# Delta rule with unnormed q and k: the norms as row factors

**Trace summary.** How to read it: one execution, slowest core, us unless ns; L and a number is a source line. 1 busy time by engine, 2 the same in 40 slices (tenths; PEclk the granted TensorE clock), 3 DMA queues, 4 the chain that set the end, 5 groups by cost and what they waited for, 6 DMA issues and landing times. The chain is left out here.

```text
span 3539.3 us, 48206 instructions
## 1 busy us (share of the span) xinstructions
PE 3218.3 (91%) x16244; PEld 2679.7 (76%) x16244; DVE 1689.5 (48%) x2776; ACT 1131.5 (32%) x2514; POOL 1037.2 (29%) x863
## 2 busy tenths in 40 slices
PE   7999987779999689796997999989999799999798
PEld 5888864568888577685875888878888588888576
DVE  3652004346666555554567554585555433333433
ACT  2111014334444355454224333343333311111321
POOL 2222212033333176652006333363333100000222
PEclk9999998989999899998998999999999899999899
DMA  3212124311111311102553322212222533333433
GB/s 137 77 71 83 71 97 129 118 54 48 45 52 28 84 57 43 53 21 94 176 168 137 123 78 89 79 64 89 78 82 65 190 101 97 97 93 98 161 120 105
DMA packets 263069, 323.20 MB, mean 91 GB/s; under 512 B 15152, under 2 KB 205616, under 8 KB 258480
## 3 DMA queue, kind: packets, MB, share of 16 engines
q1 hardware_dynamic: 211544, 239.09, 21.2%
q0 software_dynamic: 18144, 66.07, 5.2%
q10 hardware_dynamic: 33280, 16.78, 1.7%
HBM read 209.68 MB, written 112.20 MB: 91 GB/s over the span
## 5 line engine op out<-in xcount | busy, mean ns | idle before, releaser
L1942 PE MATMUL ff_bank<-ff_x_hi,ff_w_lo 128*128 128x512 f32 x1240 | 489.1, 394 | 34.3 <-DVE ff_w_lo L2122 19.7
L1943 PE MATMUL ff_bank<-ff_x_lo,ff_w_hi 128*128 128x512 f32 x1240 | 488.0, 394 | 0.0
L1944 PE MATMUL ff_bank<-ff_x_hi,ff_w_hi 128*128 128x512 f32 x1240 | 487.6, 393 | 0.0
L1925 POOL TENSOR_TENSOR ff_w_sum<-ff_w_raw 128x512 f32<-128x512 f32 x210 | 294.3, 1411 | 504.3 <-DVE ff_w_lo L2122 443.3
L1942 PEld LDWEIGHTS ff_bank<-ff_x_hi,ff_w_lo 128*128 128x128 f32 x1240 | 236.0, 190 | 86.7 <-DVE ff_w_lo L2122 22.8
L2322 PE MATMUL fd_acc<-fd_w_hi,fd_a_lo 128*128 128x512 f32 x704 | 278.0, 395 | 25.4 <-DVE fd_a_lo L2306 25.4
L176 PE MATMUL in_h_ps<-in_x_hi,in_w_lo 128*128 128x512 f32 x704 | 276.8, 393 | 25.5 <-POOL in_w_lo L153 25.5
L177 PE MATMUL in_h_ps<-in_x_lo,in_w_hi 128*128 128x512 f32 x704 | 276.2, 392 | 0.0
L178 PE MATMUL in_h_ps<-in_x_hi,in_w_hi 128*128 128x512 f32 x704 | 276.2, 392 | 0.0
L2324 PE MATMUL fd_acc<-fd_w_hi,fd_a_hi 128*128 128x512 f32 x704 | 275.8, 392 | 0.0
L2323 PE MATMUL fd_acc<-fd_w_lo,fd_a_hi 128*128 128x512 f32 x704 | 275.8, 392 | 0.0
(11 more groups left out here) (368 smaller groups left out, 6858.4 us busy)
## 6 DMA issues: line engine op xcount, KB each, us to landing
ff_w_raw<-w_gate_up SPq DMA_DIRECT2D x44, 1024.0 KB, 5.2
scratch_hT<-in_out SPq DMA_DIRECT2D x22, 1024.0 KB, 3.8
fd_a_raw<-scratch_hid SPq DMA_DIRECT2D x176, 128.0 KB, 2.1
dr_qkv<-scratch_hT SPq DMA_DIRECT2D x16, 768.0 KB, 5.0
in_w_raw<-w_in POOLq DMA_DIRECT2D x22, 512.0 KB, 3.8
scratch_hid<-ff_first SPq DMA_DIRECT2D x44, 256.0 KB, 2.3
scratch_hid<-ff_second SPq DMA_DIRECT2D x44, 256.0 KB, 2.3
in_x_raw<-xT SPq DMA_DIRECT2D x8, 1024.0 KB, 4.8
```

Source lines behind the costliest of these rows:

```text
L1925: pool.tensor_tensor(w_sum[:, SUM_SLOT[m]], w_raw[:, b, one], w_raw[:, b, two], op).then_inc(w_sum_done, 1)
L1942: pe.matmul(acc, w_lo[:, wm, ws], x_hi[:, xm, k], start=first_mm, stop=False, skip_group_check=skip)
L1943: pe.matmul(acc, w_hi[:, wm, ws], x_lo[:, xm, k], start=False, stop=False, skip_group_check=skip)
L1944: return pe.matmul(acc, w_hi[:, wm, ws], x_hi[:, xm, k], start=False, stop=last_mm, skip_group_check=skip)
```

**Timings so far.**

| what | value |
|---|---|
| time, median of 3 (lowest to highest) | 3541.81 us (3540.32 to 3545.2) |
| the profiled execution: time, span | 3540.79 us, 3539.3 us |
| TensorE busy, share of the span | 91% |
| VectorE, ScalarE, GpSimd busy | 48%, 32%, 29% |
| delta rule, 800 to 1140 us of the span: TensorE, VectorE, ScalarE, GpSimd busy | 336.23, 218.94, 159.01, 118.53 of 340 us |
| granted clock of TensorE in that stretch | 1.00 |
| granted clock of TensorE among the first tiles, 752 to 756 us | 0.50 |

**Task.**

```python
def l2_norm(x):
    xf = x.astype(jnp.float32)
    return xf * lax.rsqrt(jnp.sum(xf * xf, -1, keepdims=True) + RMS_EPS)
...
    q = l2_norm(q.reshape(B, S, GDN_HEADS, GDN_DK))
    k = l2_norm(k.reshape(B, S, GDN_HEADS, GDN_DK))
...
    # gated_delta_rule, by chunks of 64 rows
    k_beta = k * beta[..., None]
    lower = jnp.where(tri_strict, jnp.einsum('nbhid,nbhjd->nbhij', k_beta, k) * decay, 0.0)
    rhs = jnp.concatenate([v * beta[..., None], k_beta * jnp.exp(g)[..., None]], -1)
    sol = lax.linalg.triangular_solve(lower + jnp.eye(CHUNK, dtype=f32), rhs,
                                      left_side=True, lower=True, unit_diagonal=True)
    u, w = sol[..., :DV], sol[..., DV:]
    attn = jnp.where(tri_incl, jnp.einsum('nbhid,nbhjd->nbhij', q, k) * decay, 0.0)
    q_dec = q * jnp.exp(g)[..., None]
    k_dec = k * jnp.exp(g_last[..., None] - g)[..., None]

    def step(state, xs):
        q_c, k_c, u_c, w_c, attn_c, gl = xs
        v_new = u_c - jnp.einsum('bhck,bhkv->bhcv', w_c, state)
        o = jnp.einsum('bhck,bhkv->bhcv', q_c, state) + jnp.einsum('bhij,bhjv->bhiv', attn_c, v_new)
        state = state * jnp.exp(gl)[..., None, None] + jnp.einsum('bhck,bhcv->bhkv', k_c, v_new)
        return state, o
...
    o_gdn = rms_norm(o_gdn, gdn_norm_g) * jax.nn.silu(z...)
```

**Modification.** The norms are no longer applied to q and k. The grams are taken from q and k as they were loaded; the system's rows take `rn_k * rn_k * beta`, v takes `rn_k * beta`, the k of `w` takes `rn_k * rn_k * beta * exp(g)`, and o takes `rn_q / sqrt(128)` in its norm. The turns back, their copies and the scaling of q and k go; `kdec` and `kbg` move from GpSimd to VectorE; q's gram goes to the bank b3; the load of a tile waits for the grams and `qdT` of the one before in its buffer. Declarations, the counts of other semaphores and the order in the prologue are left out below.

```diff
 # SyncE
                     sp.wait_ge(turned_done, t + 4)
+                    sp.wait_ge(gram_done, t + 4)
+                    sp.wait_ge(qd_done, t + 4)
                     load(t + 4, b)
 # GpSimd
                 pool.tensor_tensor(dec[:, 0], dif[:], each(below[:]), ALU.mult).then_inc(masked, 1)
+                pool.tensor_tensor(dec[:, 1], dif[:], each(upto[:]), ALU.mult).then_inc(masked, 1)
                 pool.wait_ge(masked, 3 * t + 1)
-                pool.tensor_tensor(dec[:, 0], dec[:, 0], heads(cur[:, b, BETA]), ALU.mult).then_inc(masked, 1)
-                pool.tensor_tensor(dec[:, 1], dif[:], each(upto[:]), ALU.mult).then_inc(masked, 1)
+                pool.wait_ge(made_done, 3 * t + 3)
+                pool.tensor_tensor(dec[:, 0], dec[:, 0], heads(made[:, 2]), ALU.mult).then_inc(masked, 1)
 
             def products(t, b):
-                pool.wait_ge(scaled, 2 * t + 1)
-                for g in range(2):
-                    reached(pool, wu_done[g], t - 1)
-                pool.tensor_tensor(kbg[:, b], qk_n[:, HEADS:], heads(cur[:, b, BETA_G]), ALU.mult).then_inc(kbg_done, 1)
+                pool.wait_ge(eg_done, t + 1)
+                pool.wait_ge(loaded[b], 8 * (t - b) + 16)
                 reached(pool, o_done, 2 * t - 2)
-                pool.tensor_tensor(kdec[:, b], qk_n[:, HEADS:], heads(cur[:, b, K_DEC]), ALU.mult).then_inc(kdec_done, 1)
-                pool.wait_ge(back_copied, 2 * t + 2)
-                pool.wait_ge(eg_done, t + 1)
-                pool.tensor_tensor(qdT[:, b], qk_nT[:, 0:HEADS], eg[:, b], ALU.mult).then_inc(qd_done, 1)
+                pool.tensor_tensor(qdT[:, b], qkv[:, b, 0:HEADS], eg[:, b], ALU.mult).then_inc(qd_done, 1)
 # TensorE
-            def p_back(t, b):
-                pe.wait_ge(scaled, 2 * t + 2)
-                transposes(b0, qk_n, 0, HEADS)
-                transposes(b1, qk_n, HEADS, HEADS).then_inc(back_done, 1)
-
             def p_gram(t, b):
-                pe.wait_ge(back_copied, 2 * t + 2)
+                pe.wait_ge(ssq_done, t + 1)
                 for h in range(HEADS):
-                    pe.matmul(b0[:, h], qk_nT[:, HEADS + h], qk_nT[:, HEADS + h], start=True, stop=True)
+                    pe.matmul(b0[:, h], qkv[:, b, HEADS + h], qkv[:, b, HEADS + h], start=True, stop=True)
+                pe.wait_ge(eg_done, t + 1)
+                pe.wait_ge(dif_done, t + 1)
                 for h in range(HEADS):
-                    last = pe.matmul(b1[:, h], qk_nT[:, HEADS + h], qk_nT[:, h], start=True, stop=True)
+                    last = pe.matmul(b3[:, h], qkv[:, b, HEADS + h], qkv[:, b, h], start=True, stop=True)
                 last.then_inc(gram_done, 1)
 ...
                 if has_advance:
                     a_update(t, b, 1)
-                if has_first:
-                    p_back(m, b)
                 s_y(n, c, 2)
 # ScalarE
             def p_scale_v(t, b):
...
+                act.wait_ge(made_done, 3 * t + 3)
                 for h in range(HEADS):
-                    last = act.activation(vb[:, b, h], b2[:, h], ACT.Copy, scale=cur[:, b, BETA, h:h + 1])
+                    last = act.activation(vb[:, b, h], b2[:, h], ACT.Copy, scale=made[:, 1, h:h + 1])
                 last.then_inc(vb_done, 1)
-
-            def p_copy_back(t, b):
-                act.wait_ge(back_done, t + 1)
-                act.wait_ge(qd_done, t + 1)
-                act.activation(qk_nT[:, 0:HEADS], b0[:], ACT.Copy, scale=float(P) ** -0.5).then_inc(back_copied, 1)
-                act.activation(qk_nT[:, HEADS:], b1[:], ACT.Copy).then_inc(back_copied, 1)
...
                     p_decays(m, b)
+                s_copy_t(n, 2)
+                if has_first:
                     p_scale_v(m, b)
-                s_copy_t(n, 2)
                 if has_advance:
                     a_squares(t, b)
-                if has_first:
-                    p_copy_back(m, b)
 # VectorE
-            def p_scale(t, b):
-                dve.wait_ge(kdec_done, t + 1)
-                dve.tensor_tensor(qk_n[:, HEADS:], b1[:], heads(rn[:, 3, HEADS:]), ALU.mult).then_inc(scaled, 1)
-                dve.tensor_tensor(qk_n[:, 0:HEADS], b0[:], heads(rn[:, 3, 0:HEADS]), ALU.mult).then_inc(scaled, 1)
+            def p_factors(t, b):
+                rk = rn[:, 3, HEADS:]
+                reached(dve, vb_done, t)
+                reached(dve, masked, 3 * t)
+                dve.tensor_tensor(made[:, 0], rk, rk, ALU.mult).then_inc(made_done, 1)
+                dve.tensor_tensor(made[:, 1], rk, cur[:, b, BETA], ALU.mult).then_inc(made_done, 1)
+                dve.wait_ge(made_done, 3 * t + 2)
+                dve.tensor_tensor(made[:, 2:4], cur[:, b, BETA:BETA_G + 1:BETA_G - BETA],
+                                  made[:, 0].unsqueeze(1).broadcast_to([P, 2, HEADS]), ALU.mult).then_inc(made_done, 1)
+
+            def p_kdec(t, b):
+                dve.wait_ge(ssq_done, t + 1)
+                dve.wait_ge(cur_done, t + 1)
+                reached(dve, o_done, 2 * t - 2)
+                dve.tensor_tensor(kdec[:, b], b1[:], heads(cur[:, b, K_DEC]), ALU.mult).then_inc(kdec_done, 1)
+
+            def p_kbg(t, b):
+                dve.wait_ge(made_done, 3 * t + 3)
+                for g in range(2):
+                    reached(dve, wu_done[g], t - 1)
+                dve.tensor_tensor(kbg[:, b], b1[:], heads(made[:, 3]), ALU.mult).then_inc(kbg_done, 1)
+
+            def p_keep(t, b):
+                dve.wait_ge(newton, 4 * t + 4)
+                reached(dve, ossq_done, t - 1)
+                dve.tensor_scalar(rnq[:, b], rn[:, 3, 0:HEADS], float(P) ** -0.5, None, ALU.mult).then_inc(rnq_done, 1)
...
             def a_norm(t, b):
...
+                dve.tensor_tensor(orn[:, 3], orn[:, 3], rnq[:, b], ALU.mult).then_inc(onewton, 1)
+                dve.wait_ge(onewton, 5 * t + 5)
                 dve.tensor_tensor(on[:], o_ps[:], heads(orn[:, 3]), ALU.mult).then_inc(on_done, 1)
...
                 s_u(n, c, 1)
                 if has_first:
+                    p_kdec(m, b)
                     p_newton(m, b)
-                    p_scale(m, b)
+                    p_factors(m, b)
+                    p_kbg(m, b)
                 s_z(n, 2)
...
                 if has_advance:
                     a_norm(t, b)
+                if has_first:
+                    p_keep(m, b)
                 s_u(n, c, 3)
```

More of the change, by code:

```diff
@@ L659, in delta_rule @@
         rn = s.sb("rn", [P, 4, 2 * HEADS])
-        qk_n = s.sb("qk_n", [P, 2 * HEADS, P])
+        made = s.sb("made", [P, 4, HEADS])
+        rnq = s.sb("rnq", [P, 2, HEADS])
         vb = s.sb("vb", [P, 2, HEADS, P])
@@ L663, in delta_rule @@
         kdec = s.sb("kdec", [P, 2, HEADS, P])
-        qk_nT = s.sb("qk_nT", [P, 2 * HEADS, P])
         dif = s.sb("dif", [P, HEADS, P])
@@ L697, in delta_rule @@
         newton = s.sem("newton")
-        scaled = s.sem("scaled")
+        made_done, rnq_done = s.sem("made_done"), s.sem("rnq_done")
         vb_done = s.sem("vb_done")
@@ L702, in delta_rule @@
         masked = s.sem("masked")
-        back_done, back_copied = s.sem("back_done"), s.sem("back_copied")
         gram_done = s.sem("gram_done")
@@ L780, in _ @@
                 sp.wait_ge(turned_done, t + 2)
+                sp.wait_ge(gram_done, t + 2)
+                sp.wait_ge(qd_done, t + 2)
                 load(t + 2, t)
@@ L831, in masks @@
                 pool.tensor_tensor(dec[:, 0], dif[:], each(below[:]), ALU.mult).then_inc(masked, 1)
+                pool.tensor_tensor(dec[:, 1], dif[:], each(upto[:]), ALU.mult).then_inc(masked, 1)
                 pool.wait_ge(masked, 3 * t + 1)
-                pool.tensor_tensor(dec[:, 0], dec[:, 0], heads(cur[:, b, BETA]), ALU.mult).then_inc(masked, 1)
-                pool.tensor_tensor(dec[:, 1], dif[:], each(upto[:]), ALU.mult).then_inc(masked, 1)
+                pool.wait_ge(made_done, 3 * t + 3)
+                pool.tensor_tensor(dec[:, 0], dec[:, 0], heads(made[:, 2]), ALU.mult).then_inc(masked, 1)
             def products(t, b):
-                pool.wait_ge(scaled, 2 * t + 1)
-                for g in range(2):
-                    reached(pool, wu_done[g], t - 1)
-                pool.tensor_tensor(kbg[:, b], qk_n[:, HEADS:], heads(cur[:, b, BETA_G]), ALU.mult).then_inc(kbg_done, 1)
+                pool.wait_ge(eg_done, t + 1)
+                pool.wait_ge(loaded[b], 8 * (t - b) + 16)
                 reached(pool, o_done, 2 * t - 2)
-                pool.tensor_tensor(kdec[:, b], qk_n[:, HEADS:], heads(cur[:, b, K_DEC]), ALU.mult).then_inc(kdec_done, 1)
-                pool.wait_ge(back_copied, 2 * t + 2)
-                pool.wait_ge(eg_done, t + 1)
-                pool.tensor_tensor(qdT[:, b], qk_nT[:, 0:HEADS], eg[:, b], ALU.mult).then_inc(qd_done, 1)
-            pool.sem_inc(kdec_done, 1)
+                pool.tensor_tensor(qdT[:, b], qkv[:, b, 0:HEADS], eg[:, b], ALU.mult).then_inc(qd_done, 1)
             pool.sem_inc(qd_done, 1)
@@ L896, in p_turn @@
```

(38 more changed lines are left out.)

**After the run.** Run time went up by 1.5%.

The changed kernel takes 3595.78 us (median of 4, 3592.7 to 3599.03) against 3542.64 us (3540.32 to 3545.2): the ratio is 1.0153, 95% interval 1.0137 to 1.0169. It is slower by 53 us. The profiled execution took 3592.7 us, its span is 3590.8 us.

A forecast was written before the change was run, and what follows sets the result against it. TensorE was taken to bound the delta-rule stage; +38 us for the wait over 14 rounds, less some 7 us in the first two tiles, gave +31, about 3573 us; a few clock falls on top made 3580 us, range 3561 to 3612.

The forecast's parts named there:

- That VectorE would stand for the count `o_done`, and for how long: Delta-rule round: kdec ahead of Newton waits until 982.96 us, Z starts 2.7 us later, TensorE stands some 3.1 us.
- That a round would lose 2.7 us by it: Delta-rule rounds holding all three tiles: Z's delay costs 2.7 us each, +38 us over 14 rounds.
- The small added step in the output's norm and the kept factor: Delta-rule round: one more small step and the kept factor delay the fourth U a little; no separate size given.
- That the clock would fall in a few of the gaps, some 7 us in all: TensorE's new gaps: granted clock falls to 0.50 in a few, each fall costing maybe 2 to 3 us.
- The prediction's 2 to 3 us: TensorE behind a new gap: what one fall of the granted clock may cost.
- The first two tiles: Start of the delta rule: these tiles skip the wait and lose turns at half clock, saving some 7 us.
- The way to the other side: Delta-rule rounds: `o_done` comes early enough, removed turns save 0.6 us a round, 3526 us; faster given 0.06.

**Why the prediction was right, and where it missed.**

**The main cause** of the measured outcome is one wait at the wrong place. The product kdec was put on VectorE ahead of the Newton steps, and it waits until the tile two earlier, whose buffer it reuses, is through its update step (the count `o_done`). VectorE runs its program in order, so Newton, the factors, kbg and the solve's Z stand behind it for 3.29 us in each of the 14 rounds that hold all three tiles; behind the gap that this makes on TensorE, TensorE's clock falls to half. With kdec alone moved behind the third U the kernel took 3529.98 us instead of 3595.78 us, which makes the change a gain of 12.8 us on the kernel before. With only that wait added to the kernel before, it took 3585.64 us against 3542.74. The count is also a late one: by the code the old kdec is read only by the first half of the update step (L983, from 970.07 us in the round shown), which has a count of its own (`kv_done`), and the second half (L986) starts 1.08 us after it. No run waited for that count instead.

**The sum by rounds.** Against the 28.66 us of a round before, the change without the badly placed wait saves 0.82 us (27.84), kdec with its wait at the head of the line costs 3.07 us at full clock (30.91, measured with TensorE's gap filled by matmuls of no use), and the clock that falls in the gap costs 1.67 us in the mean (32.58). Together +3.92 us, and 14 rounds make +54.9 us; the stage grew by 50.5 us, so its other parts, nearly all of it the first two tiles, save 4.4 us.

**That VectorE would stand for the count `o_done`, and for how long:** right. The prediction put the third Z 2.7 us later after the U ahead of it; it came 2.65 us later, and TensorE's gap of "some 3.1 us" was 2.96 us.

**That a round would lose 2.7 us by it:** too much. The step that missed was to carry Z's delay over to the round. Before the change the third product did not start with Z: it stood behind the turns back, and its first weight load began 0.95 us after Z's start (983.75 against 982.80 us):

```profile
983.75 0.97 PEld L948 LDWEIGHTS dr_b<-dr_Z,dr_T 128*128 128x128 f32 x8
```

Now it begins 0.46 us after it, as soon as the first half of Z is there. With the gap filled, the round was 30.91 - 28.66 = 2.25 us longer, 31.5 us over 14 rounds and not 38. The small added step in the output's norm and the kept factor delayed the fourth U by little: counted from the second U it came 2.25 us later with the gap filled than before the change, against 2.19 us for the third.

**That the clock would fall in a few of the gaps, some 7 us in all:** the term that was mis-sized most. It fell in all 14: the eight matmuls behind each gap took 2.01 to 2.08 us, where they take 1.16 us at full clock, and the granted clock was 0.50 for some 6.8 us in seven of the rounds and 3.4 us in the other seven. With the gap filled, and nothing else, the kernel took 3570.52 us, 25.3 us less. A fall cost 1.67 us in the mean, 2.1 us where the clock stayed low for the longer time and 1.2 us where for the shorter (rounds of 33.0 and 32.1 us against 30.91). The prediction's 2 to 3 us, for which it named no row, fits the longer ones only. Part of the low stretch costs nothing, as it lies in the gap itself: in a round with the longer one the clock was down from about 973.6 us, and TensorE's next matmul began at 975.19. The page "TensorE: Matmul & The Clock Gate" of the Trainium skill tells in its section "HAM oscillation — how this bites in real kernels" of a kernel whose engine waits in each K tile, starts each tile at the low clock, and so pays the transition every time and not once. The trace agrees in that the fall is paid in 14 of 14 rounds, here behind gaps of 2.96 us, which are shorter than the waits of that kernel.

**The first two tiles:** forecast to save 7 us; they save 4.6 us. From the first turn to the last update matmuls ahead of the first badly placed wait it takes 55.81 us (719.45 to 775.26) where it took 60.37 us (720.94 to 781.31). The turns at half clock are gone, as the prediction said, but the second tile keeps a gap, of 2.90 us where it was 3.42 us, and the half clock behind it.

**Two misses worked against each other.** Forecast were 38 us for the wait, 7 us saved by the first tiles and 7 us for the clock; measured were 31.5, 4.6 and 23.4 us (14 times 1.67), together 50.3 us of the 50.5 us by which the stage grew. The wait taken too high made up for some of the clock taken too low, and to that extent the forecast of 3580 us came as near to 3595.78 us by luck.

**The way to the other side,** that o_done might come early enough and the kernel end at 3526 us, did not occur in the changed kernel. With kdec moved behind the wait's end the kernel came near that figure: 3529.98 us.

**What to carry to other kernels.**

On an engine that runs in order, ask of every wait that moves with an operation what stands behind it: an operation that nobody needs soon must not hold its wait ahead of the chain that everybody needs. Move it to a place where the count is complete and the engine waits anyway, before judging the change itself. And where TensorE was busy without a break, such a wait can be paid twice, once as the gap and once as half clock behind it (here 3.07 and 1.67 us a round); price both.

**What the runs showed of the hardware.**

Filling a gap with twelve matmuls whose result nobody reads made the kernel 25.3 us faster, though TensorE did more.

Gaps of the same length did not always end alike. After 2.96 us the granted clock fell to 0.50 in 14 of 14 rounds, but it stayed there for 6.8 us in seven of them and for 3.4 us in seven. After 2.15 us (once 2.38 us), in the kernel before with the wait added, it fell in seven of 14 rounds, and six of the 13 that can be measured from gap to gap were some 1.3 us longer than the others. After 1.11 us, with kdec put behind kbg but still ahead of Z, it fell in seven of 14, which made the rounds some 1.4 us longer. A gap of 2.90 us in the second tile ended at half clock in the changed kernel and at full clock in the profile of the kernel with the filled gaps, where no extra matmuls had run yet. With the gap of 1.11 us the times of ten runs spread over 12.9 us (3549.8 to 3562.72), where those of five runs with kdec late spread over 4.9 us. What decides a single gap no run here shows.

A Newton step of VectorE over 8 elements a partition took 1.12 us in the kernel before while GpSimd ran a mask product. The two lines from the timeline of the kernel before:

```profile
980.05 1.28 POOL L834 TENSOR_TENSOR dr_dec<-dr_dif,dr_upto 128x512 f32<-128x512 f32 x1
...
980.23 1.12 DVE L1216 TENSOR_TENSOR dr_rn<-dr_rn,dr_ssq 128x8 f32<-128x8 f32 x1
```

It ended 0.02 us after GpSimd's product. In the kernel before with only the wait added, GpSimd stands from 971.62 to 974.82 us, and the same step at 973.65 us takes 0.17 us. In the changed kernel, where GpSimd stands at that time too, it also takes 0.17 us:

```profile
973.15 0.17 DVE L1204 TENSOR_TENSOR dr_rn<-dr_rn,dr_ssq 128x8 f32<-128x8 f32 x1
```

The page "SBUF — State Buffer" of the Trainium skill, in its section "SBUF: two separate sides", says that a VectorE operation with two inputs in SBUF, as this one, and a GpSimd operation that reads SBUF need the same pair of ports, and that whichever starts first holds it for its whole instruction while the other is blocked. The two ends that fall together agree with it, though no run here took that alone.
